# Four normalised retention blocks moved from ScalarE to VectorE in the merge stage

**Trace summary.** How to read it: one execution, slowest core, us unless ns; L and a number is a source line. 1 busy time by engine, 2 the same in 40 slices (tenths; PEclk the granted TensorE clock), 3 DMA queues, 4 the chain that set the end, 5 groups by cost and what they waited for, 6 DMA issues and landing times.

```text
span 3004.7 us, 50520 instructions; the slowest of 8 cores (2994.4 to 3004.7 us)
## 1 busy us (share of the span) xinstructions
PE 2592.2 (86%) x12801; PEld 1266.6 (42%) x13056; DVE 1980.9 (66%) x3853; ACT 1624.3 (54%) x2625; POOL 1101.3 (37%) x1181
## 2 busy tenths in 40 slices
PE   0246898998989999898989989898989989899997
PEld 0013444444544444454444445444444435444443
DVE  1163667676676767676776767777686776767563
ACT  0152655646465665647465573746556474656641
POOL 1032344334343333333434434343333333433341
PEclk9767999999999999999999999999999999999998
DMA  9979354555645455554656455564545556454542
GB/s 142 154 155 197 123 186 154 184 170 156 203 143 183 157 190 164 165 186 152 185 158 197 150 175 175 155 198 146 190 151 178 169 158 207 130 172 158 156 142 99
DMA packets 233300, 497.07 MB, mean 165 GB/s; under 512 B 25280, under 2 KB 25408, under 8 KB 233024
## 3 DMA queue, kind: packets, MB, share of 16 engines
q1 hardware_dynamic: 222336, 472.34, 49.8%
q0 software_dynamic: 10688, 21.50, 6.0%
HBM read 448.12 MB, written 85.98 MB: 178 GB/s over the span
## 4 chain that ended last, share of the span: by engine, by line
PE 42%; issue 19%; DVE 17%; ACT 10%; DMA 6%; POOL 3%; SPq 2%; DVEq 1%; ACTq 0%; POOLq 0%
PE pb L397 21%; PE pb L417 11%; PE pb L496 5%; DMA hscr<-xa 5%; ACT wkB L577 2%; POOL retT L1045 2%; DVE wkA L804 2%; DVE wkB L796 2%; ACT wkB L568 2%; DVE wkA L775 1%; ACT L577 1%; ACT wkB L579 1%; DVE ob L888 1%; ACT hT L509 1%; ACT wkB L583 1%
## 5 line engine op out<-in xcount | busy, mean ns | idle before, releaser
L397 PE MATMUL pb<-hT,ring 128*128 128x512 bf16 x4991 | 1176.6, 385 | 10.8 <-issue 2.4
L397 PEld LDWEIGHTS pb<-hT,ring 128*128 128x128 bf16 x5120 | 506.0, 99 | 602.6 <-issue 60.9
L417 PE MATMUL pb<-ring,hT 128*128 128x512 bf16 x2000 | 468.0, 382 | 19.1 <-DMA ring<-wscr 16.7
L1009 POOL TENSOR_TENSOR wkB<-wkB,wkA 128x512 f32<-128x512 f32 x128 | 175.4, 1389 | 575.1 <-DVE wkB L796 575.1
L397 PE MATMUL pb<-lruT,ring 128*128 128x512 bf16 x995 | 266.0, 410 | 104.1 <-DVE wkA L788 102.6
L792 DVE SCALAR_TENSOR_TENSOR wkA<-wkA 128x512 f32<-128x512 f32 x128 | 91.6, 716 | 331.4 <-ACT wkA L572 331.3
L417 PEld LDWEIGHTS pb<-ring,hT 128*128 128x128 bf16 x2048 | 198.7, 98 | 226.0 <-issue 21.9
L397 PE MATMUL pb<-retT,ring 128*128 128x512 bf16 x1006 | 240.7, 379 | 23.9 <-POOL retT L1045 12.4
L496 PE MATMUL pb<-wout_sb,mrg 128*128 128x512 bf16 x994 | 233.7, 381 | 3.9 <-POOL mrg L1024 2.3
L1029 POOL TENSOR_TENSOR qk<-wkA 128x512 bf16<-128x512 f32 x128 | 161.6, 1269 | 191.4 <-DVE wkA L836 191.1
L546 ACT CAST wkA<-wkA 128x512 bf16<-128x512 f32 x128 | 79.1, 618 | 243.4 <-DVE wkA L788 243.4
(11 more groups left out here) (99 smaller groups left out, 4271.0 us busy)
## 6 DMA issues: line engine op xcount, KB each, us to landing
ring<-wscr SPq DMA_DIRECT2D x1152, 256.0 KB, 3.1
xa<-x SPq DMA_DIRECT2D x64, 512.0 KB, 3.9
hscr<-xa SPq DMA_DIRECT2D x64, 512.0 KB, 4.6
rot<-rot SPq DMA_DIRECT2D x128, 256.0 KB, 3.6
ob<-hscr SPq DMA_DIRECT2D x64, 512.0 KB, 4.3
out<-ob SPq DMA_DIRECT2D x64, 512.0 KB, 3.1
wscr<-wpack POOLq DMA_DIRECT2D x18, 1024.0 KB, 51.4
wout_sb<-wout POOLq DMA_DIRECT2D x1, 2048.0 KB, 42.8
```

Of the source, the lines that this page charges most:

```text
L397: o = e.matmul(b[:], w[0][:, kc * 128:(kc + 1) * 128], rhs(kc), start=kc == 0, stop=kc == 7)
L417: o = e.matmul(b[:], hT[t % 3][:, kc, s * 128:(s + 1) * 128], w[kc // 2][:, (kc % 2) * 512:(kc % 2) * 512 + 512], start=kc == 0, stop=kc == 7)
L1009: e.tensor_tensor(ta[c % 2], ta[c % 2], ti[c % 2], ALU.mult).then_inc(g_u, 1)
```

**Starting point.**

- median of 3 runs: 3005.08 us (3004.71 to 3006.07)
- time of the profiled execution: 3006.46 us
- span of its slowest core: 3004.7 us (all cores 2994.4 to 3004.7)
- granted TensorE clock, by core: 0.960 to 0.964
- TensorE matmul busy: 2592.2 us, 86%
- VectorE busy: 1980.9 us, 66%
- ScalarE busy: 1624.3 us, 54%
- GpSimd busy: 1101.3 us, 37%
- chain that ended last: TensorE 42%, issue 19%, VectorE 17%, ScalarE 10%, DMA 6%, GpSimd 3%

**Computes.**

```python
proj = h @ w_in                        # h = layer_norm(x), 8192 x 1024 per core
q, k, v, g_ret, x_lru, g_lru, m_ret, m_lru = jnp.split(proj, offsets, axis=-1)
ret = chunk_retention(rotary(q), rotary(k), v)
ret = head_group_norm(ret, gn_g, gn_b)             # (o - mu) * rsqrt(var + eps) * g + b
ret_branch = (jax.nn.silu(g_ret) * ret) @ w_ret_proj
hl = rg_lru(causal_depthwise_conv(x_lru, conv_w, conv_b), ...)
lru_branch = (jax.nn.silu(g_lru) * hl) @ w_lru_proj
merged = sigmoid(m_ret + b0) * ret_branch + sigmoid(m_lru + b1) * lru_branch
out = layer_norm(alpha * h + merged @ w_out)
```

**Modification.** The scale and shift of retention blocks 4 to 7 (`yn_`) is computed by VectorE's `tensor_scalar` in place of ScalarE's `activation`, with the same inputs, output buffers and formula. VectorE does blocks 4 and 5 ahead of the input statistics `bn_` of pair 0 and blocks 6 and 7 behind them. GpSimd does the products `ret_` of blocks 4 and 5 ahead of its power `pow_` and those of 6 and 7 behind it. Blocks 0 to 3 stay on ScalarE. A new semaphore `d_yn` counts VectorE's blocks, and `a_yn` now counts four to a tile.

```diff
--- before.py
+++ after.py
@@ -317,8 +317,8 @@
 
         d_init, d_dq, d_st, d_mv, d_lve, d_h1, d_h2, d_rot, d_sT, d_S, d_gst, d_gmv, d_gv = sems(
             "d_init d_dq d_st d_mv d_lve d_h1 d_h2 d_rot d_sT d_S d_gst d_gmv d_gv")
-        d_cv, d_ti, d_ta, d_scan, d_tr, d_tl, d_f1, d_fst, d_fmv, d_fve, d_f2, d_f3 = sems(
-            "d_cv d_ti d_ta d_scan d_tr d_tl d_f1 d_fst d_fmv d_fve d_f2 d_f3")
+        d_cv, d_ti, d_ta, d_scan, d_tr, d_tl, d_f1, d_fst, d_fmv, d_fve, d_f2, d_f3, d_yn = sems(
+            "d_cv d_ti d_ta d_scan d_tr d_tl d_f1 d_fst d_fmv d_fve d_f2 d_f3 d_yn")
 
         g_init, g_lrs, g_rot, g_grs, g_gs, g_ret, g_u, g_carry, g_lru, g_mrg, g_frs = sems(
             "g_init g_lrs g_rot g_grs g_gs g_ret g_u g_carry g_lru g_mrg g_frs")
@@ -356,8 +356,10 @@
                     e.wait_ge(a_xh, g)
                 elif k == "G":
                     e.wait_ge(a_tg, g)
+                elif k == "X" and ii < 4:
+                    e.wait_ge(a_yn, tt * 4 + ii + 1)
                 elif k == "X":
-                    e.wait_ge(a_yn, g)
+                    e.wait_ge(d_yn, tt * 4 + ii - 3)
                 elif k == "XL":
                     e.wait_ge(d_cv, 6 * g)
                 elif k == "GL":
@@ -635,9 +637,6 @@
                         tr_(m, c0)
                     if isD:
                         tai_(t, c0)
-                    if isE and p == 0:
-                        yn_(m, 4)
-                        yn_(m, 5)
                     if isD:
                         av_(t, c0)
                     if p and isA:
@@ -645,9 +644,6 @@
                         hT_(a, 2 * p - 1)
                     if isE:
                         tl_(m, c0)
-                    if isE and p == 0:
-                        yn_(m, 6)
-                        yn_(m, 7)
                     if isD:
                         tai_(t, c1)
                         av_(t, c1)
@@ -879,6 +875,13 @@
                 e.tensor_tensor(gve[b][:], gmv[:, :, 1], small[:, hp * 2:hp * 2 + 2], ALU.add)
                 e.tensor_scalar(gng[b][:], gmv[:, :, 0], -1.0, None, ALU.mult).then_inc(d_gv, 1)
 
+            def yn_(t, c):
+                g = t * 8 + c
+                e.wait_ge(g_ret, g - 1)
+                e.wait_ge(p_X, g + 1)
+                e.tensor_scalar(yn[c % 2][:], pb[plan.bank[("X", t, c)]][:], vecs[:, V_GNG, c:c + 1], vecs[:, V_GNB, c:c + 1],
+                                ALU.mult, ALU.add).then_inc(d_yn, 1)
+
             def f1_(t, s):
                 k = t * NS + s
                 o = ob[s % 2]
@@ -913,8 +916,14 @@
                     c0, c1 = 2 * p, 2 * p + 1
                     if p and isE:
                         tl_(m, c0 - 1)
+                    if isE and p == 0:
+                        yn_(m, 4)
+                        yn_(m, 5)
                     if isA:
                         bn_(a, p)
+                    if isE and p == 0:
+                        yn_(m, 6)
+                        yn_(m, 7)
                     if isD:
                         ti_(t, c0)
                     if isA:
@@ -1040,7 +1049,10 @@
 
             def ret_(t, c):
                 g = t * 8 + c
-                e.wait_ge(a_yn, g + 1)
+                if c < 4:
+                    e.wait_ge(a_yn, t * 4 + c + 1)
+                else:
+                    e.wait_ge(d_yn, t * 4 + c - 3)
                 e.wait_ge(a_tg, g + 1)
                 e.tensor_tensor(retT[:, c, :], yn[c % 2][:], tg[c % 4], ALU.mult).then_inc(g_ret, 1)
 
@@ -1051,11 +1063,14 @@
                     c0, c1 = 2 * p, 2 * p + 1
                     if p and isE:
                         mrg_(m, c0 - 1)
+                    if isE and p == 0:
+                        ret_(m, 4)
+                        ret_(m, 5)
                     if isA:
                         pow_(a, p)
                     if isE and p == 0:
-                        for c in range(4, 8):
-                            ret_(m, c)
+                        ret_(m, 6)
+                        ret_(m, 7)
                     if isD:
                         u_(t, c0)
                         u_(t, c1)
```

**Predicted.** In the first merge pair TensorE was not the bound: it waited on VectorE, late because of ScalarE. 15 tiles x 2.9 us gave 43 us at best, about 38 after hindrance and clock: 2967 us, range 2953 to 2992.

**Effect.** The kernel now needs 1.4% less time.

The changed kernel takes 2962.03 us (median of 4 runs), the kernel before 3004.89 us in the same comparison. The ratio is 0.9858, with a 95% interval of 0.9839 to 0.9878: 43 us, 1.4% faster. In some executions, whatever the kernel, the cores of one die are granted a lower clock and the time is longer (3131.91 us in one of these four), so all ratios here, those of the experiments too, are of the undisturbed executions alone.

The account below looks back on a forecast made before the run.

Parts of the forecast that it names:

- The main cause: First merge pair: VectorE idles 6.08 us for late ScalarE; moving four activations, some 3.1 us, fills that with about 2.8 us.
- everything behind it ... comes about 2.9 us earlier: First merge pair: VectorE's first convolution starts near 1548.4, not 1551.3, and all behind it shifts 2.9 us, persisting through later pairs.
- such hindrance: VectorE and GpSimd slowing each other: with the clock, a little off the 43 us, leaving about 38 us.
- a granted clock that may fall when TensorE pauses less: TensorE's clock may drop: with VectorE and GpSimd's hindrance, a little off the 43 us, leaving about 38 us.
- One reading in the chain: First merge pair: ScalarE's third and fourth normalisation wait for GpSimd's four products, which start only behind the power at 1541.15.
- The pause of 2.94 us: TensorE's wait before its second LRU projection, for a PSUM bank VectorE's second convolution empties, comes about 2.9 us earlier.
- The way to a slower kernel: VectorE's third and fourth passes wait for GpSimd products stretched over 1.5 us each: 0.6 us lost a tile, 3014 us; slower 0.07.

**Why the prediction was right in its time and wrong in two of its terms.**

Forecast were 2967 us, 38 us less than before; measured were 2962 us, 43 us less.

**The main cause** of the measured 43 us is the one that was named. In the first pair of the merge stage VectorE's convolutions came late because VectorE stood 4.54 and 1.54 us for ScalarE, and the moved work filled that wait. ScalarE's square roots end 3.3 us earlier (3.4 forecast). VectorE's four passes fit into its idle time. The first convolution of the pair starts 1.76 us earlier. With TensorE's pauses filled with repeated matmuls in both kernels, so that the clock is at full throughout on both sides, a pass of the main loop is 1.82 us shorter. This shift arises in the first pair and persists to the end of the pass, as was said. Over 15 tiles it is 27 us. The clock gave another 12 us (below). The rest, about 4 us, lies in the start of the kernel, where none of the moved work runs and which varies by more than that from kernel to kernel.

It took both parts of the change. With the passes on VectorE, but GpSimd's old order (the power first, then all four products), VectorE stood 2.11 and 0.42 us for the products and the kernel took 0.998 (0.9948 to 1.0012) of the time before. With GpSimd's new order alone, ScalarE keeping its work, it took 0.9938. Together they bring 1.4%.

**The step that failed: "everything behind it ... comes about 2.9 us earlier".** The shift was mis-sized; it measured 1.76 us. The forecast gave VectorE 10.1 us from its first moved pass to the convolution, and it took 11.3 (from 4.36 to 15.64 us after the pass's first gate cast). The four moved passes were nearly as priced, 0.72 us from one start to the next against 0.7. What was not priced is that two other VectorE passes, the LRU's gate product and the first scaling of the next input, now run beside GpSimd's last two products and take 1.41 and 2.29 us in the mean, in place of 0.69 and 1.28 us, 1.7 us together. With those two products cut to 8 of 512 columns the passes took 0.68 and 1.28 us again and the convolution started another 1.54 us earlier. The forecast took off 5 us in the whole kernel for such hindrance and for the clock; the hindrance alone cost about 1.5 us a pass, 23 us in 15.

The trace of the kernel before held a sign of it. There VectorE's scaling was under way when GpSimd began its first product, and that product took 1.94 us; the three behind it took 1.26 us each in the median:

```profile
1541.15 1.94 POOL L1045 TENSOR_TENSOR retT<-yn,wkB 128x512 bf16<-128x512 f32 x1
```

**The term with the wrong sign: "a granted clock that may fall when TensorE pauses less".** The granted clock rose, from 0.960 to 0.964 by core to 0.963 to 0.967. The kernel before ran 1.76 stretches of 3.4 us at 1.2 GHz in a pass, nearly always one behind the 2.94 us pause of the first pair; the changed kernel has 1.30. With the pauses filled, no stretch was left in either kernel, and the difference of a pass fell from 2.64 to 1.82 us. So 0.82 us a pass, about 12 us in 15, is clock. The trace of before showed that pauses can cost clock: the eight matmuls behind the 2.94 us pause took 3.56 us there, and eight like them earlier in the same pair 1.89 us. That the change would save some of these stretches, it did not show.

The two errors offset each other. A tile was to gain 2.9 us, less 0.3 us for hindrance and clock, which is 2.6 us; it gained 1.82 us by the shift and 0.82 us by the clock, 2.64 us. The mechanism was right, the closeness of the time is partly luck.

**One reading in the chain was too strong.** ScalarE's third and fourth normalisation were said to wait for GpSimd's products. Only the fourth waited, 0.45 us; the third followed ScalarE's own work without idle time, as this row of the kernel before shows:

```profile
1543.24 0.78 ACT L627 ACTIVATE yn<-pb,vecs_sb 128x512 f32<-128x512 f32 x1
```

So the products held ScalarE up by about 0.5 us (0.6 us were gained at the square roots when only their order was changed), and the rest of the 3.3 us is the four activations themselves.

**The pause of 2.94 us** was said to come earlier, and it does; it is as long as ever. Its length is set by the distance between the two convolutions of the pair on VectorE, which the change does not touch: 4.83 us from TensorE's start behind the first to its start behind the second, in either kernel. What TensorE got back is the pauses of 0.76 and 0.78 us before its two retention projections: in the pass of the changed kernel that was read the first is gone and the second is down to 0.28 us.

**The way to a slower kernel** was VectorE's queue waiting for GpSimd's products, if these stretched by over 1.5 us each. They did not: in the changed kernel only the fourth stretched, by 0.45 us, and VectorE waited for the products 2.7 us in the whole span. That VectorE's queue can give the gain back is shown all the same, by the run with GpSimd's old order.

**What to carry to other kernels.**

When work moves to an engine with idle time, lay out not only its own passes but which passes of its neighbour they now run beside: here two untouched passes, which had merely come to lie beside GpSimd's products, took 1.7 us longer, and 1.1 us of a planned 2.9 us were lost. Where a moved step has a buffer handshake with a third engine, move that engine's step in its queue too, or the in-order queue may give the gain back. And compare how long the same matmuls take behind each pause before pricing it: a pause can cost more than its length.

**What the runs showed of the hardware.**

- **VectorE and GpSimd hold each other up.** The gate product, which reads two 128x512 tiles of SBUF, took 0.69 us alone and 1.41 us beside GpSimd's product, the 128x1024 scaling 1.28 and 2.29 us; GpSimd's fourth product took 1.72 us in place of 1.27. The Trainium skill says so in "SBUF — State Buffer", section "SBUF: two separate sides": a VectorE operation with two SBUF inputs and a GpSimd operation that reads SBUF share a port pair under an exclusive lock, and the later one waits for the whole instruction. The traces agree, in who waits and nearly in how long: the gate product begins 0.43 us into GpSimd's third product of 1.27 us and takes 1.39 us in the median, where the rest of the product and its own 0.69 us would make 1.53; in the kernel before, the scaling began first and took its 1.28 us, and it was the product that took 1.94 us. The passes fell back to 0.68 and 1.28 us once the products were cut. The moved passes, which read PSUM, took 0.80 us each, beside the products or not.
- **More matmuls, less time.** Repeating 24 matmuls a pass in the pauses brought the granted clock of a pass from 0.98 to 1.00 and made the kernel before 1.3% faster. The pauses are no longer than 2.94 us, and those of the next two pairs of columns last about 2 us; half-clock stretches stood behind these as well.
- **Which pause is followed by half clock shifts with timing.** In the kernel before, a stretch began behind the pause of the first pair (pair 0) in 103 of 112 passes, in the changed kernel in 35 of 112; behind that of pair 1 in 9 and 46, behind that of pair 2 in 85 and 56. With two of GpSimd's products cut short the pause of pair 0 was 1.7 us and 4 of 112 passes had a stretch behind it; behind that of pair 1, which still lasted 2.0 us, it was 20. No run here settles what decides it.
